# Combining gathered rows by twos instead of fours ahead of a dense stretch

## The edit

Combines of slots below `PAIRED_END` (384) take two picks each; from there on they take four. The column group of a pick stays its number modulo four, so that the first two pairs of a tile start the four groups and the last two stop them. `v_used` counts pairs: a combine of four adds two, and the waits divide by two. The adder of the four groups and all else is left as it was.

```diff
--- before.py
+++ after.py
@@ -29,6 +29,7 @@
 V_RING = 8
 QUAD = 32
 SIDE = 4
+PAIR = 2
 ALPHA = 2.0 ** 0.25
 LN_EPS = 1e-5
 LEAST = -3.0e38
@@ -1322,6 +1323,7 @@
         DENSE_AT = FRONTS_AT + (TILES - 2) * SPAN + STAGE_SLOTS + CHUNK_SLOTS + 1
         DENSE_END = SLOTS - 16
         NEAR_END = DENSE_AT - 6
+        PAIRED_END = DENSE_AT // SIDE * SIDE
 
         def tiles(body, last):
             for t in range(GATHERED):
@@ -1481,7 +1483,7 @@
                     elif n == 0:
                         pool.wait_ge(idx_v_ready, t + 2)
                     if g >= V_RING:
-                        pool.wait_ge(v_used, (g - V_RING) // SIDE + 1)
+                        pool.wait_ge(v_used, (g - V_RING) // PAIR + 1)
                     pool.indirect_dma_start(out=v_ring[:, g % V_RING, :], out_offset=None, in_=peer_v,
                                             in_offset=bass.IndirectOffsetOnAxis(ap=idx_v[:, t % KEPT, n:n + 1], axis=0)
                                             ).then_inc(v_landed[g % V_RING], 16)
@@ -1503,21 +1505,22 @@
                 def combine(t, s, n):
 
                     g = PICKS * t + n
-                    if n % SIDE < SIDE - 1:
+                    rows = PAIR if g < PAIRED_END else SIDE
+                    if n % rows < rows - 1:
                         return
+                    picks = range(g - rows + 1, g + 1)
                     pe.wait_ge(diag_ready, g + 1)
-                    if n == SIDE - 1 and t > 0:
+                    if n == rows - 1 and t > 0:
                         pe.wait_ge(acc_copied, t)
-                    for c in range(SIDE):
-                        at = g - SIDE + 1 + c
+                    for at in picks:
                         pe.wait_ge(v_landed[at % V_RING], 16 * (at // V_RING + 1))
                     for half in range(2):
-                        for c in range(SIDE):
-                            slot = (g - SIDE + 1 + c) % V_RING
+                        for at in picks:
+                            slot, c = at % V_RING, at % SIDE
                             last = pe.matmul(acc[c * QUAD:(c + 1) * QUAD, half * 512:(half + 1) * 512],
                                              spread_w[:, slot, :], v_ring[:, slot, half * 512:(half + 1) * 512],
-                                             start=(n == SIDE - 1), stop=(n == PICKS - 1))
-                    last.then_inc(v_used, 1)
+                                             start=(n < SIDE), stop=(n >= PICKS - SIDE))
+                    last.then_inc(v_used, rows // PAIR)
 
                 def to_T(source):
                     for k in range(KC):
@@ -1706,7 +1709,7 @@
                     if g == 0:
                         act.wait_ge(comb_ready, SIDE)
                     if g >= V_RING:
-                        act.wait_ge(v_used, (g - V_RING) // SIDE + 1)
+                        act.wait_ge(v_used, (g - V_RING) // PAIR + 1)
                     act.activation(spread_w[:, g % V_RING, :], comb[:, :], ACT.Copy,
                                    scale=w_v[:, h % 2, j:j + 1]).then_inc(diag_ready, 1)
 
@@ -2195,7 +2198,7 @@
                         elif n == 2 and t > 0:
                             weigh(t - 1, 1 - s, PHEADS - 1)
                         if n == LAG and t > 0:
-                            norm3_a(t, h2[:, 1 - s, :], acc[:, :], v_used, PICKS // SIDE * t)
+                            norm3_a(t, h2[:, 1 - s, :], acc[:, :], v_used, PICKS // PAIR * t)
                         if n == LAG + 4 and t > 0:
                             norm3_b(t, h2[:, 1 - s, :])
                         slot = PICKS * t + n
@@ -2215,7 +2218,7 @@
 
                 def last(t, s):
                     weigh(t - 1, 1 - s, PHEADS - 1)
-                    norm3_a(TILES, h2[:, 1 - s, :], acc[:, :], v_used, PICKS // SIDE * t)
+                    norm3_a(TILES, h2[:, 1 - s, :], acc[:, :], v_used, PICKS // PAIR * t)
                     norm3_b(TILES, h2[:, 1 - s, :])
 
                 tiles(body, last)
```

## The computation

```python
def peer_ffn(h, w_q, sub_keys, u, v):
    ...
    expert = i1 * PEER_N_KEYS + i2          # (batch, seq, 8 heads, 16 picks)
    gates = jax.nn.softmax(best, axis=-1)
    ...
    def per_block(inp):
        xb, eb, gb = inp
        act = jnp.einsum('bthkd,btd->bthk', u[eb], xb).astype(jnp.float32)
        w = (gb * jax.nn.gelu(act, approximate=False)).astype(v.dtype)
        return jnp.einsum('bthk,bthkd->btd', w, v[eb])
```

## Baseline

| what | value |
|---|---|
| median of 3 runs | 3893.19 us (3881.89 to 3896.96) |
| profiled execution | 3889.2 us, span 3887.2 us |
| TensorE busy | 3044.3 us, 78% |
| VectorE busy | 2341.5 us, 60% |
| ScalarE busy | 1034.7 us, 27% |
| GpSimd busy | 1863.7 us, 48% |
| gathers of `u`, of `v` | 768 each, 1096 and 1130 ns of GpSimd each |
| combine matmul records | 3072, in 192 combines of 16 |
| DMA | 1076.28 MB, mean 277 GB/s |

### Its profile

The page is one execution under the profiler, slowest core; times in us unless marked ns, Lnnn a source line. Parts: engine busy times, 40 slices in busy tenths (PEclk is TensorE's granted clock), DMA queues, the critical chain, the costliest instruction groups (busy, mean ns, idle before and its releaser), DMA issues.

```text
span 3887.2 us, 41060 instructions
## 1 busy us (share of the span) xinstructions
PE 3044.3 (78%) x14346; PEld 2051.2 (53%) x14346; DVE 2341.5 (60%) x4958; ACT 1034.7 (27%) x2806; POOL 1863.7 (48%) x1594
## 2 busy tenths in 40 slices
PE   8999969989878465566565553769999977999994
PEld 6878846565564332232232220446777755677771
DVE  3430057676400777778787778776666577666654
ACT  2320023232202122332332321222232322232322
POOL 3332200000000366676676666777655577656555
PEclk9999979999989787777787775568999976999997
DMA  3323142121042499999999999999999999999998
GB/s 122 121 82 114 70 175 68 47 78 47 33 173 89 163 373 370 341 368 373 341 368 349 346 388 372 323 329 382 409 409 409 409 356 333 393 409 409 409 409 316
DMA packets 313782, 1076.28 MB, mean 277 GB/s; under 512 B 33264, under 2 KB 56688, under 8 KB 311936
## 3 DMA queue, kind: packets, MB, share of 16 engines
q0 software_dynamic: 221184, 805.40, 54.6%
q1 hardware_dynamic: 92416, 268.57, 18.2%
HBM read 1037.67 MB, written 36.18 MB: 276 GB/s over the span
## 4 chain that ended last, share of the span: by engine, by line
DMA 17%; PE 15%; POOL 13%; DVE 12%; issue 7%; another core or an unknown queue 3%; ACT 1%; POOLq 0%; DVEq 0%; ACTq 0%
DMA u_ring<-in_u_dram,idx 10%; POOL v_ring L1485 7%; DMA v_ring<-in_v_dram,idx_v 7%; POOL u_ring L1473 7%; PE small L1628 5%; DVE u_ring L1890 5%; PE acc L1517 4%; PE wide L1644 4%; PE small L1616 1%; PE wide L1556 1%; PE small L1571 1%; DVE work L2015 1%; DVE work L2096 0%; DVE work L2101 0%
## 5 line engine op out<-in xcount | busy, mean ns | idle before, releaser
L1473 POOL DMA_INDIRECT u_ring<-in_u_dram,idx x768 | 841.5, 1096 | 1158.4 <-DVE idx L2106 789.3
L1485 POOL DMA_INDIRECT v_ring<-in_v_dram,idx_v x768 | 868.1, 1130 | 481.7 <-issue 204.9
L1517 PE MATMUL acc<-v_ring,spread_w 128*32 128x512 f32 x3072 | 516.5, 798 | 470.3 <-DMA v_ring<-in_v_dram,idx_v 326.5
L1890 DVE CUSTOM_DVE_ANT_0 u_ring<-u_ring,h 128x1024 f32<-128x1024 f32 x406 | 493.2, 1223 | 391.4 <-DMA u_ring<-in_u_dram,idx 363.9
L1890 DVE CUSTOM_DVE_ANT_0 u_ring<-u_ring,wide 128x1024 f32<-128x1024 f32 x362 | 439.0, 1217 | 164.2 <-DMA u_ring<-in_u_dram,idx 98.0
L1517 PEld LDWEIGHTS acc<-v_ring,spread_w 128*32 128x32 f32 x3072 | 103.9, 131 | 745.8 <-issue 607.2
L1628 PE MATMUL small<-pwq 128*128 128x256 f32 x2048 | 466.4, 381 | 1.1 <-DMA pwq<-in_uT_dram 1.1
L1628 PEld LDWEIGHTS small<-pwq 128*128 128x128 f32 x2048 | 386.5, 190 | 84.7 <-issue 28.1
L1710 ACT ACTIVATE spread_w<-comb,w_v 128x32 f32<-128x32 f32 x768 | 199.1, 311 | 353.0 <-remote 178.7
L1616 PE MATMUL small<-work 128*128 128x64 f32 x1024 | 190.9, 371 | 65.7 <-DVE work L2146 64.4
L1616 PEld LDWEIGHTS small<-work 128*128 128x128 f32 x1024 | 184.6, 282 | 107.1 <-DVE work L2146 88.0
(11 more groups left out here) (326 smaller groups left out, 4981.1 us busy)
## 6 DMA issues: line engine op xcount, KB each, us to landing
pwq<-in_uT_dram SPq DMA_DIRECT2D x128, 512.0 KB
pwq<-in_v_dram SPq DMA_DIRECT2D x128, 512.0 KB
w_nat<-in_w_nat_dram SPq DMA_DIRECT2D x6, 2048.0 KB, 8.7
nat_dram<-stage SPq DMA_DIRECT2D x48, 256.0 KB, 2.2
u_ring<-in_u_dram,idx POOLq DMA_INDIRECT x768
v_ring<-in_v_dram,idx_v POOLq DMA_INDIRECT x768
scanT_dram<-stage SPq DMA_DIRECT2D x22, 512.0 KB, 2.9
w_tr<-in_w_tr_dram SPq DMA_DIRECT2D x18, 512.0 KB, 3.6
```

Of the source, the lines that this page charges most:

```text
L1473: pool.indirect_dma_start(out=u_ring[:, g % U_RING, :], out_offset=None, in_=peer_u, in_offset=bass.IndirectOffsetOnAxis(ap=idx[:, t % KEP ...
L1485: pool.indirect_dma_start(out=v_ring[:, g % V_RING, :], out_offset=None, in_=peer_v, in_offset=bass.IndirectOffsetOnAxis(ap=idx_v[:, t % K ...
L1517: last = pe.matmul(acc[c * QUAD:(c + 1) * QUAD, half * 512:(half + 1) * 512], spread_w[:, slot, :], v_ring[:, slot, half * 512:(half + 1) ...
L1890: dve.tensor_tensor_reduce(out=row, in0=row, in1=against, scale=1.0, scalar=0.0, op0=ALU.mult, op1=ALU.add, accum_out=act_u[:, (n // TOPK) ...
```

## A guess before measuring

The prediction took the stretch before the dense part as nearly DMA bound, with GpSimd's waits for V slots keeping queues from filling. It summed 3893 - 35 (fuller queues) + 7 (later fronts) = 3865 us, range 3832 to 3900.

## Timing with the edit

Run time went up by 1.2%.

The changed kernel takes 3943.12 us (median of 10 runs, 3929.6 to 3962.51) against 3896.14 us for the kernel before (10 runs): a ratio of 1.0125, 95% interval 1.0104 to 1.0145. It is slower by some 47 us, and 43 us above the upper end of the forecast range. The profiled execution took 3936.63 us, span 3934.8 us.

What follows compares the result with a forecast made beforehand.

Steps and rivals of the forecast that it cites:

- the step that was to bring the gain: Before the dense stretch, pairs free V slots two gathers (about 6 us) earlier, so most GpSimd waits go: -35 us.
- The stretch is nearly DMA bound, so shorter waits for V slots fill the queues: 1400 to 2300 us: DMA 96% busy at 360 GB/s; most of GpSimd's 108 us of V-slot waits should go.
- The ceiling: Most that fuller DMA queues could gain at 392 GB/s: 73 us in 1400 to 2300 us, some 90 in the paired part.
- the term of -35 us: Gain before the dense stretch from fuller DMA queues, counted as well under half of the some 90 us possible.
- A pair takes as long as four rows: TensorE combines before the dense stretch: 3.64 us at 1.2 GHz, 1.92 at 2.4; 96 more combines add 180 to 350 us.
- That fits, and costs 7 us: Added combines fit on TensorE, 62% busy, but front stages of later tiles come later and VectorE sometimes waits: +7 us.
- The other side: TensorE at half clock paces the front chain, VectorE and gathers stall: some 3915 us; slower by over 0.5% had chance 0.14.

## Looking back

### Why the prediction was wrong

The forecast was 3865 us: 35 us gained by filling the DMA queues, 7 us lost by added TensorE time. The kernel went from 3896 to 3943 us, +1.25%.

The main cause is the step that was to bring the gain: slots of the V ring released by twos, with GpSimd's V gathers waiting for pairs. With that one wait of GpSimd put back to groups of four, everything else as changed, the ratio fell from 1.0125 to 1.0044; with TensorE releasing by fours it fell to 1.0038. With the wait by pairs kept, but pairs that took half of TensorE's time, it stayed at 1.0134 (all four column groups) or 1.0099 (half of the columns). The kernel before, with its combines of four simply done twice, took 1.0045: added TensorE time alone costs some 0.4%, and that is the size of what is left with the wait put back. The two don't add up in each kernel, since 1.0134 was measured without the added time.

How the waits by pairs do it is open. (A front is the work on a later tile, attention, queries and top picks, that every engine does in the same slots as the gathered rows.) The loss lies beside the fronts, where VectorE waits longer for their results, but two pairs multiplied directly one behind the other also lost 0.9%, though they overlapped: TensorE's time was that of before and the two releases were 0.03 us apart. So it is not shown that sooner gathers, rather than the waits by pairs as such, do the harm.

Point by point:

- *The stretch is nearly DMA bound, so shorter waits for V slots fill the queues.* This step failed. The 108 us of GpSimd's waits for V slots fell only to 78 us, where most of them were to go, and VectorE's waits before its dots fell from 144 to 62 us. But the queues did not fill: 344 GB/s were moved instead of 360. VectorE's program order holds the dots and the fronts' steps, and its waits for front results rose from 33 to 118 us; GpSimd then stood for U slots, 87 us instead of 20. Where no front is in work, in slots 337 to 384, twos took 133.0 us and fours 132.7, though GpSimd's waits for V slots fell from 17.8 to 1.2 us: they were slack. The ceiling was too high as well: its 392 GB/s was the rate of 100 us, and over all of these slots the kernel before moved 371, at 98% DMA. By that rate the ceiling in the 900 us is an estimated 27 us and not 73, some 34 us in the whole paired part and not 90, so the term of -35 us took all of it. What was measured in its place is a loss.
- *A pair takes as long as four rows.* Right for a pair by itself: 3.63 us at 1.2 GHz and 1.91 us at 2.4 GHz. TensorE's busy time rose by 144 us in all, less than the 180 to 350 forecast; the granted clock was higher. The Trainium skill, TensorEngine Tiling (Array Packing), Key Properties, says that tiles operate independently and run matmuls in parallel; the traces agree: a pair spread over all four column groups took 1.06 us against 1.91 us over two, and two pairs directly one behind the other took 1.94 us together.
- *That fits, and costs 7 us.* Undersized. Doing the combines of four twice cost 0.45%, some 18 us, though TensorE was busy for only 660 of 900 us. VectorE waited longer before its dots (188 us instead of 144) and not at fronts (20 us instead of 33).
- *The other side: TensorE, 85 to 90% busy at half clock, sets the pace of the front chain, 3915 us.* The forecast gave any slower outcome a chance of 0.14. The place was right, the cause was not. VectorE did stall on the fronts, but TensorE was 70% busy (630.7 of 900 us), at a higher granted clock (0.85 instead of 0.77), and the stall was as large with the time of a pair halved (130 us of front waits).
- *TensorE's finer waits*, which the forecast did not price, cost nothing by themselves: the kernel before with these waits alone took 0.999.

One path was tried and is not the one. TensorE's signal of a front's key product can come long after the product's recorded end. A pause of GpSimd behind each key product brought it within 3 us of the end and cut VectorE's wait for it from 37 to 11 us, but the ratio stayed at 1.0137. And with V gathers waiting by fours again the same signal was 5.2 to 9.7 us late, in a kernel 0.8% faster than the changed one. The signals of the two other products were not tried. A second rival was not tried: that this stretch, with every engine in a fixed order, loses by almost any shift in the order of events. Of the changes tried below slot 384, only TensorE's finer waits cost nothing.

### What to carry to other kernels

Before you free buffers sooner, look at what the engine that waits longest does in its program order besides using them: if it also serves another chain, its waits can move there, as VectorE's did here (before dots 82 us less, for fronts 85 us more). Take a ceiling for a DMA gain from the whole stretch in which the other chain is absent and not from its best 100 us, and don't count as a gain what the issuing engine waits while the DMA engines are 98% busy: here 16.6 us of such waits went and no time with them. Price an added load off the critical path by doing the old work twice in its old place: here 163 us more TensorE time cost 18 us. And look in the trace of an experiment whether the edit made what it was to make: two pairs one behind the other were to double TensorE's time, and it stayed.

### What the runs showed of the hardware

- TensorE's signals can come long after the recorded end of the matmul that gives them. In the changed kernel the key product of one front ended at 1736.8 us and its semaphore was updated at 1751.7; ScalarE began at 1751.67. In the kernel before, the attention product's came up to 11.35 us after. Between 1400 and 2300 us of either kernel ScalarE's updates came within 3.6 us of the recorded end, and TensorE's for combines in the busy dense stretch (2750 to 2850 us of the kernel before) within 0.04 us. The profile's ends of matmuls are modelled, so no run tells whether the matmul or only its signal was late.
- These late signals go with GpSimd's gathers in time. Over all eleven traces an instruction of ScalarE or VectorE that uses a front's product or transposes stood for 5 us or more past their recorded end 83 times; 60 times it began 1.5 us or more after GpSimd's last gather instruction, against 50 of the 344 that stood for less. The count alone does not tell the cause, since GpSimd also runs out of free slots while the others stand, and in the changed kernel it was so for 1 of 8. In the kernel with the pauses, the signal of the key product came 0.0 to 2.9 us after the end. Which part of the chip holds them, no run here tells. The Trainium skill, TensorE: Matmul & The Clock Gate, Part 3, says that matmuls start and end in program order, so that one signal on the last is enough; nothing here speaks against the order, but the end on record is not the time of the signal.
- Column groups share TensorE's time: eight records over two groups took 1.91 us, sixteen over four 1.92, and eight over four 1.06, all at 2.4 GHz. The order hardly matters: eight over two groups and, directly behind them, eight over the other two took 1.94 us together.
